# A convolution moved ahead of the step sizes on VectorE, and attention values multiplied by pairs of heads

## The diff under test

In the stage "xbc" VectorE now runs the third convolution, and the low part of slot 4, before it begins on the step sizes; the low parts of slots 4 and 5 move, and ScalarE's copies and sums are put in another order. TensorE's first step of the stage "q" comes after the transposes of the running sums. In the second attention the values of heads h and h + 1 are multiplied together, block by block in turns of the two heads: the first key block (512 columns) in one turn of the loop, the other three (384, 256 and 128 columns) in the next, and those of the last pair behind the loop. The weights get five buffers of their own (AW), and both heads of a pair are copied out (SYH, SYL) after the second of the two turns.

```diff
@@ -220,7 +220,9 @@
         VTOK = at("VTOK", A + 80, [P, NT, D])
         SYH = at("SYH", A + 0, [P, KC, T], F32R)
         SYL = at("SYL", A + 64, [P, KC, T], F32R)
-        EX = [at(f"EX{i}", o, [P, SBC]) for i, o in enumerate((16, 21, 192))]
+        EX = [at(f"EX{i}", o, [P, SBC]) for i, o in enumerate((16, 21))]
+        AW = [at(f"AW{i}", o, [P, SBC]) for i, o in enumerate((192, A + 32, A + 42, A + 37, A + 2))]
+        AW_OF = [4 if h == 2 else h % 4 for h in range(SB_HEADS)]
         EXH = [at(f"EXH{i}", 26 + 5 * i, [P, SBC], F32R) for i in range(2)]
         EXL = [at(f"EXL{i}", 36 + 5 * i, [P, SBC], F32R) for i in range(2)]
 
@@ -746,7 +748,6 @@
             slot(Step(2), "xbc", (hl, hl), midway=step_rows)
             slot(Step(3), "xbc", (hl, hl))
             slot(Step(4), "xbc", (hl, hl), midway=running_sums)
-            slot_step(0, "q", (hl, hl))
             pe.wait_ge(cst_ready, 1)
             for c in range(NT):
                 mm = nc.tensor.transpose(PS[0:64, 7, c * P:(c + 1) * P], CST[:, c, :], IDENT[:])
@@ -796,7 +797,7 @@
                                           XDD[:, c, g * T:(g + 1) * T], start=True, stop=True)
                 mm.then_inc(st_ps, 1)
 
-            for k in range(1, 5):
+            for k in range(5):
                 slot_step(k, "q", (hl, hl))
             pe.wait_ge(xc_ready, COUNT["xbc"] - 1)
             pe.wait_ge(tok_ready, 1)
@@ -1049,24 +1050,30 @@
                                                   start=False, stop=True, skip_group_check=True)
                 mm.then_inc(tri_done, 1)
 
-            def sb_values(h):
-                pb = (h % 2) * 64
-                pe.wait_ge(a_ready, h + 1)
-                if h >= 2:
-                    pe.wait_ge(so_lo, h - 1)
-                for kc in range(NT):
-                    mm = nc.tensor.matmul(PS[pb:pb + 64, 4 * (h % 2) + 3, kc * P:T], VTOK[:, kc, h * 64:h * 64 + 64],
-                                          EX[h % 3][:, SB_OFF[kc]:SB_OFF[kc] + T - kc * P], start=kc == 0,
-                                          stop=True, skip_group_check=True)
-                mm.then_inc(sb_pv, 1)
+            def sb_values(h, kcs):
+                if kcs[0] == 0:
+                    pe.wait_ge(a_ready, h + 2)
+                    if h >= 2:
+                        pe.wait_ge(so_lo, h)
+                for kc in kcs:
+                    for u in range(2):
+                        mm = nc.tensor.matmul(PS[u * 64:u * 64 + 64, 4 * u + 3, kc * P:T],
+                                              VTOK[:, kc, (h + u) * 64:(h + u) * 64 + 64],
+                                              AW[AW_OF[h + u]][:, SB_OFF[kc]:SB_OFF[kc] + T - kc * P], start=kc == 0,
+                                              stop=True, skip_group_check=True)
+                if kcs[-1] == NT - 1:
+                    mm.then_inc(sb_pv, 1)
 
             for i in range(SB_HEADS + 2):
                 if i < SB_HEADS:
                     zs(i)
                 if 1 <= i <= SB_HEADS:
                     tri(i - 1)
-                if i >= 2:
-                    sb_values(i - 2)
+                if i >= 3 and i % 2:
+                    sb_values(i - 3, (0,))
+                if i >= 4 and i % 2 == 0:
+                    sb_values(i - 4, (1, 2, 3))
+            sb_values(SB_HEADS - 2, (1, 2, 3))
             mixed("wo", ((SYH, SYL), (SYH, SYL)), (so_lo, lambda k: max(2 * k + 2, SB_HEADS - 1)))
             feed_forward(1, "wo")
             ln_stats("down1", 1)
@@ -1173,20 +1180,21 @@
             xbc(1)
             tables("natural_log_exp_and_others")
             a(AEXP[:], col("a_log", 0, SSM_HEADS), ACT.Exp).then_inc(aexp_ready, 1)
+            split_hi(Step(0), 1, 4)
+            gate_sums(range(0, 6))
             act.wait_ge(dt_u, 2)
             a(ET[:], ET[:], ACT.Exp).then_inc(dt_e, 1)
             act.wait_ge(dt_w, 1)
             a(LN1[:], W1[:], ACT.Ln).then_inc(dt_l, 1)
-            split_hi(Step(0), 1, 4)
-            gate_sums(range(0, KC))
+            gate_sums(range(6, KC))
             split_hi(Step(0), 1, 5)
             act.wait_ge(dt_x, 1)
             a(DDT[:], DDT[:], ACT.Exp).then_inc(dt_d, 1)
             tables("silu_and_others")
             xbc(2)
+            split_hi(Step(0), 1, 6)
             act.wait_ge(csp_ps, 1)
             a(CSX[0:64], PS[0:64, 7, :], ACT.Copy).then_inc(csx_hi, 1)
-            split_hi(Step(0), 1, 6)
             xbc(3)
             xbc(4)
             tables("exp_and_others")
@@ -1587,28 +1595,30 @@
 
                 flat = PS[:, 4 * (h % 2):4 * (h % 2) + 3, :].rearrange("p b t -> p (b t)")[:, 0:SBC]
                 act.wait_ge(tri_done, h + 1)
-                a(EX[h % 3][:], flat, ACT.Exp).then_inc(a_ready, 1)
+                if h >= 4:
+                    act.wait_ge(sb_pv, (h - 4) // 2 + 1)
+                a(AW[AW_OF[h]][:], flat, ACT.Exp).then_inc(a_ready, 1)
 
             def sb_out_hi(h):
                 pb = (h % 2) * 64
-                act.wait_ge(sb_pv, h + 1)
+                act.wait_ge(sb_pv, h // 2 + 1)
                 a(SYH[pb:pb + 64, h // 2, :], PS[pb:pb + 64, 4 * (h % 2) + 3, :], ACT.Copy).then_inc(so_hi, 1)
 
             for i in range(SB_HEADS + 2):
                 if i < SB_HEADS:
-                    ex = EX[i % 3]
+                    ex = EX[i % 2]
                     flat = PS[:, 4 * (i % 2):4 * (i % 2) + 3, :].rearrange("p b t -> p (b t)")[:, 0:SBC]
                     act.wait_ge(sz_ps, i + 1)
-                    if i >= 3:
-                        act.wait_ge(sb_pv, i - 2)
+                    if i >= 2:
+                        act.wait_ge(sp_lo, 2 * i - 2)
                     own.did(a(ex[:], flat, ACT.Exp))
                     own.settle()
                     for cc in SB_PARTS:
                         a(ex[:, cc], ex[:, cc], ACT.Ln, bias=1.0).then_inc(sz_exp, 1)
                 if 1 <= i <= SB_HEADS:
                     weights(i - 1)
-                if i >= 2:
-                    sb_out_hi(i - 2)
+                for h in (i - 4, i - 3) if i >= 4 and i % 2 == 0 else (i - 3, i - 2) if i == SB_HEADS + 1 else ():
+                    sb_out_hi(h)
             act.wait_ge(so_lo, SB_HEADS)
             load_ple(1)
             mixed("wo", lambda: split_ple_hi(1))
@@ -1754,6 +1764,8 @@
             xbc(Step(1))
             dve.wait_ge(w_lo, 3)
             split_lo(Step(0), 1, 3)
+            xbc(Step(2))
+            split_lo(Step(0), 1, 4)
 
             dve.wait_ge(ut_ps, 1)
             own.did(v.tensor_copy(UT[:], PS[:, 5, 0:SMALL * NT].rearrange("p (c h) -> p c h", c=NT)))
@@ -1765,7 +1777,6 @@
             dve.wait_ge(dt_w, 1)
             own.did(v.tensor_scalar(T0[:], W1[:], -1.0, HALF_ULP, ALU.add, ALU.max))
             own.did(v.tensor_scalar(T1[:], W1[:], 1.0, None, ALU.is_equal))
-            split_lo(Step(0), 1, 4)
             own.settle()
             own.did(v.reciprocal(T0[:], T0[:]))
             own.did(v.tensor_tensor(T1[:], T1[:], ET[:], ALU.mult))
@@ -1784,7 +1795,7 @@
             own.did(v.scalar_tensor_tensor(DA[:, :, S], DT[:, :, S], -1.0,
                                            AEXP[:].unsqueeze(1).to_broadcast([P, NT, SSM_HEADS]), ALU.mult, ALU.mult))
             v.tensor_copy(DA[:, :, SSM_HEADS:24], DT[:, :, 32:SMALL]).then_inc(da_ready, 1)
-            xbc(Step(2))
+            split_lo(Step(0), 1, 5)
 
             dve.wait_ge(cs_ps, 1)
             sums = PS[:, 6, 0:24 * NT].rearrange("p (c h) -> p c h", c=NT)
@@ -1793,7 +1804,6 @@
             v.tensor_copy(CST[:, :, 32:SMALL], sums[:, :, SSM_HEADS:24]).then_inc(cst_ready, 1)
             own.settle()
             v.tensor_tensor(DDT[:], total, CST[:, :, S], ALU.subtract).then_inc(dt_x, 1)
-            split_lo(Step(0), 1, 5)
             dve.wait_ge(dt_d, 1)
             v.tensor_tensor(DDT[:], DDT[:], DT[:, :, S], ALU.mult).then_inc(tok_ready, 1)
             xbc(Step(3))
@@ -2371,8 +2381,7 @@
                         dve.wait_ge(sp_hi, 2 * i + n + 1)
                         v.tensor_tensor(EXL[i % 2][:, cc], ex[:, cc], EXH[i % 2][:, cc].bitcast(F32),
                                         ALU.subtract).then_inc(sp_lo, 1)
-                if i >= 2:
-                    h = i - 2
+                for h in (i - 4, i - 3) if i >= 4 and i % 2 == 0 else (i - 3, i - 2) if i == SB_HEADS + 1 else ():
                     pb = (h % 2) * 64
                     dve.wait_ge(so_hi, h + 1)
                     v.tensor_tensor(SYL[pb:pb + 64, h // 2, :], PS[pb:pb + 64, 4 * (h % 2) + 3, :],
```

## The program it belongs to

```python
# first block: state-space branch
xbc = jax.nn.silu(_causal_depthwise_conv(xbc, conv_w, conv_b))      # 1280 channels, 4 taps
dt = jax.nn.softplus(dt_raw + dt_bias)                              # 16 step sizes per token
a = dt * (-jnp.exp(a_log))
a_cs = jnp.cumsum(a, axis=-1)                                       # within chunks of 128 tokens
decay_states = jnp.exp(a_cs[..., -1:] - a_cs)
...
# second block: attention, 16 heads of 64
z = jnp.einsum('bhqd,bhkd->bhqk', qblk, kh) * scale
log_1m = jnp.where(mask, jax.nn.log_sigmoid(-z), 0.0)
rev = lax.cumsum(log_1m, axis=3, reverse=True)
log_a = jax.nn.log_sigmoid(z) + (rev - log_1m)
a = jnp.where(mask, jnp.exp(log_a), 0.0)
return jnp.einsum('bhqk,bhkd->bhqd', a, vh)
```

## Where the time went without the edit

| | |
|---|---|
| time, median of three runs | 2034.87 us |
| profiled execution: its time, its span | 2034.61 us, 2032.8 us |
| TensorE busy | 1943.8 us, 96% of the span |
| VectorE busy | 1103.3 us, 54% |
| ScalarE busy | 786.1 us, 39% |
| GpSimd busy | 179.4 us, 9% |
| chain that ended last: TensorE, VectorE, ScalarE | 81%, 9%, 5% |

### One profiled run, no edit

The page is one execution under the profiler, slowest core; times in us unless marked ns, Lnnn a source line. Parts: engine busy times, 40 slices in busy tenths (PEclk is TensorE's granted clock), DMA queues, the critical chain, the costliest instruction groups (busy, mean ns, idle before and its releaser), DMA issues.

```text
span 2032.8 us, 23317 instructions
## 1 busy us (share of the span) xinstructions
PE 1943.8 (96%) x9168; PEld 1577.3 (78%) x9168; DVE 1103.3 (54%) x1337; ACT 786.1 (39%) x1014; POOL 179.4 (9%) x128
## 2 busy tenths in 40 slices
PE   6889999999999997999999999899999999999996
PEld 4666788877788886888888888788777888888885
DVE  6775352245435899854555533543566645555434
ACT  5433342245423654452322322543564623223223
POOL 4500000000001454120000000200000200000001
PEclk9899999999999999999999999999899999999998
DMA  9211223211132112112232233232002122322321
GB/s 382 69 57 51 95 83 103 103 54 48 66 103 83 63 63 93 63 63 85 101 103 84 102 105 112 74 101 96 12 1 73 63 88 98 103 86 99 110 97 63
DMA packets 26443, 177.72 MB, mean 87 GB/s; under 512 B 2817, under 2 KB 4993, under 8 KB 5890
## 3 DMA queue, kind: packets, MB, share of 16 engines
q1 hardware_dynamic: 24784, 167.24, 23.9%
q10 hardware_dynamic: 1586, 9.44, 1.2%
HBM read 174.58 MB, written 2.10 MB: 87 GB/s over the span
## 4 chain that ended last, share of the span: by engine, by line
PE 81%; DVE 9%; ACT 5%; issue 3%; DMA 1%; POOL 0%; DVEq 0%; ACTq 0%
PE PS L556 22%; PE PS L558 22%; PE PS L557 22%; DVE PS L2082 3%; PE PS L1048 2%; PE PS L1058 2%; PE PS L624 1%; PE PS L623 1%; PE PS L622 1%; DMA RAW<-w 1%; PE PS L917 1%; PE PS L898 1%; ACT X L1457 1%; DVE XC L1741 1%; DVE WL L1647 1%
## 5 line engine op out<-in xcount | busy, mean ns | idle before, releaser
L556 PE MATMUL PS<-H,WH 128*128 128x512 f32 (+1 forms) x1616 | 626.0, 387 | 37.3 <-DVE XC L1741 12.7
L557 PE MATMUL PS<-L,WH 128*128 128x512 f32 (+1 forms) x1616 | 618.0, 382 | 0.0
L558 PE MATMUL PS<-H,WL 128*128 128x512 f32 (+1 forms) x1616 | 618.0, 382 | 0.0
L1647 DVE TENSOR_TENSOR WL<-RAW,WH 128x2048 fp32r<-128x2048 f32 x136 | 315.1, 2317 | 268.7 <-ACT WH L1088 264.4
L556 PEld LDWEIGHTS PS<-H,WH 128*128 128x128 f32 x1616 | 306.0, 189 | 105.6 <-issue 24.9
L1088 ACT ACTIVATE WH<-RAW 128x2048 fp32r<-128x2048 f32 x144 | 274.6, 1908 | 220.2 <-PE PS L558 182.4
L558 PEld LDWEIGHTS PS<-H,WL 128*128 128x128 f32 x1616 | 305.7, 189 | 59.3
L557 PEld LDWEIGHTS PS<-L,WH 128*128 128x128 f32 x1616 | 306.0, 189 | 57.7 <-issue 0.8
L442 POOL TENSOR_TENSOR L<-X,H 128x512 fp32r<-128x512 f32 x32 | 44.7, 1404 | 1339.8 <-ACT H L1459 761.2
L1528 ACT ACTIVATE TT<-TT 128x512 f32<-128x512 f32 x44 | 27.8, 632 | 310.4 <-DVE TT L2311 310.4
L556 PE MATMUL PS<-FH,WH 128*128 128x512 f32 (+1 forms) x376 | 142.8, 380 | 0.0
(11 more groups left out here) (346 smaller groups left out, 2643.1 us busy)
## 6 DMA issues: line engine op xcount, KB each, us to landing
RAW<-w SPq DMA_DIRECT2D x148, 1024.0 KB, 4.9
ADA<-w_ada ACTq DMA_DIRECT2D x4, 1024.0 KB, 24.1
ADA<-w_ada SPq DMA_DIRECT2D x4, 1024.0 KB, 22.6
GA<-w_gate SPq DMA_DIRECT2D x1, 4096.0 KB, 19.5
PWR<-w_ple ACTq DMA_DIRECT2D x2, 1024.0 KB, 4.9
out<-X SPq DMA_DIRECT2D x8, 256.0 KB, 2.1
X<-x_t SPq DMA_DIRECT2D x2, 512.0 KB, 6.3
X<-x_t ACTq DMA_DIRECT2D x2, 512.0 KB, 7.3
```

The costliest lines, as they stand in the source:

```text
L556: nc.tensor.matmul(ps, wh, xh, start=start, stop=False, skip_group_check=skip)
L557: nc.tensor.matmul(ps, wh, xl, start=False, stop=False, skip_group_check=skip)
L558: return nc.tensor.matmul(ps, wl, xh, start=False, stop=stop, skip_group_check=skip)
L1647: v.tensor_tensor(WL[:, p], RAW[:, p], WH[:, p].bitcast(F32), ALU.subtract).then_inc(w_lo, 1)
```

## Timing with the edit

The edit saved 1.2% of the run time.

| | before | after |
|---|---|---|
| time, median | 2034.09 us (4 runs, 2031.65 to 2035.59) | 2009.43 us (4 runs, 2007.58 to 2012.99) |
| ratio | | 0.9882, 95% interval 0.9863 to 0.9901 |
| profiled execution: time, span | 2034.61, 2032.8 us | 2007.70, 2005.8 us |
| TensorE, VectorE, ScalarE busy | 1943.8, 1103.3, 786.1 us | 1924.5, 1097.2, 786.3 us |

A forecast was written before the change was run, and what follows sets the result against it. TensorE was taken to bound both places: 15 us from the state-space set-up and net 10 us from the attention, together 25 us, gave 2034.9 - 25 = 2010 us, 8 times in 10 between 2002 and 2019 us.

The forecast's parts named there:

- Both mechanisms: Set-up: early third convolution frees the fifth slot's banks, 15 us; second attention: values of two heads overlap, net 10 us.
- The convolution's early place: State-space set-up: third convolution first removes the 9.4 us wait and shortens later ones; 8 to 17 us, likeliest 15 us.
- The pairs: Second attention: 512-column turn needs about 1.0 us, other blocks about 1.6 us; 11 us over 14 turns, net 10 us.
- end of the loop: Behind the attention loop: last two heads copied out together, output projection waits some 1.5 us, leaving net 10 us.
- The forecast for the later waits: State-space set-up: TensorE's 3.3 us convolution wait and 3.0 us XDD wait each shrink to about 1 us.
- the clock: State-space set-up: slow first matmuls behind each wait (0.77 us) largely go too, some 2 us.
- What had been feared: Set-up: later step sizes stall the running sums as long as the fifth slot waited; with non-overlapping pairs, about 2037 us.
- the forecast without the overlap: Second attention: if the halves do not overlap, only the set-up gain is left, about 2021 us.
- The forecast's floor: Attention turn: ScalarE's weights end at 1477.18 us, 0.95 us before next scores; a turn loses 0.95 or 0.7 us.
- the forecast of 10 us: Second attention: about 0.8 us over 14 turns, 11 us, less the wait behind the loop: net 10 us.

The follow-up runs named there:

- the convolution's part alone: Kernel before plus only the state-space set-up edits (third convolution first, moved low parts, ScalarE's order, later "q" step), second attention unchanged: 2013.74 us, ratio 0.9899.

## Looking back

### Why the prediction was right, and which of its terms were off

The forecast was 2010 us and the kernel took 2009.4 us, 24.7 us less. The main cause is two gains on TensorE, which sets the time in both places. The third convolution, run ahead of the step sizes, frees the PSUM banks of the fifth weight slot in time: TensorE waited 9.4 us ahead of that slot before and does not wait there after. Put back alone, it costs 12.0 us. And the values of two heads, multiplied into different halves of the PSUM partitions, overlap: 1.08 us in place of 1.93 us for the 512-column products of a pair; without the overlap the kernel takes 14.3 us more. Both mechanisms were forecast. That the total came within 1 us of the forecast is in part luck, since errors in its terms cancelled.

**The convolution's early place: as forecast, and larger than its sum.** The forecast was that the third convolution ahead of the step sizes frees PSUM before the fifth weight slot is due. With it put back alone, the kernel took 2021.4 us in place of 2009.4 us, and TensorE again waited 10.0 us ahead of that slot. The forecast for the later waits was 3.3 and 3.0 us shrinking to about 1 us each; they measured 2.1 and 0.7 us. The term that was too small was the clock: 2 us were set down for slow products behind the waits. The stage ended 17.8 us earlier, of which 12.9 us are waits and about 5 us the products that had run at 0.43 us and not at 0.23 us. The forecast was 15 us. What had been feared, that later step sizes would stall the running sums, did not come: they were ready at 83.2 us, 1.1 us later than before, and TensorE began the sums at 83.7 us without a wait. Some 1.3 us were given back near 800 us, where the granted clock was lower after (0.75 and 0.88 in two stretches of 14 us, 0.80 and 0.96 before), so 16.4 us arrive at the second attention.

**The pairs: mechanism right, end of the loop undersized.** The forecast read from the states product (two 512-column products in 1.01 us) that products into PSUM partitions 0 to 63 and 64 to 127 overlap. The pair of 512-column products took 1.08 us. With both heads in one half and nothing else changed it took 1.93 us, the turns came back to the 7.04 us mean of before, and the kernel took 2023.7 us; the forecast without the overlap had been 2021 us. The Trainium skill, "TensorE: Matmul & The Clock Gate", Part 3 (Packing small matmuls), states that small products at different tile positions run at the same time in one array, and that the column position follows the partition where the PSUM output starts; this case agrees, with 1.08 against 1.93 us. "TensorEngine Tiling (Array Packing)" of the Trainium skill, Theoretical Speedup, puts it at up to 2 times for 64 columns; the 512-column pair reached 1.93 / 1.08 = 1.8 times, and the blocks of 384 to 128 columns 2.80 / 1.52 = 1.8 times.

The forecast's floor, that the next scores wait until ScalarE has taken the weights out of PSUM, was also there: in the turn with the 512-column pair TensorE waits 0.32 us for ScalarE. A turn lost 0.87 us on average (0.8 us was forecast), over the 12 turns between head 3 and head 15 10.4 us. The first turns gained about 0.9 us more.

The step that was wrong is the end of the loop. The forecast had one wait of 1.5 us ahead of the output projection, and it measured 1.5 us. It missed a second: the last pair may write its PSUM halves only after the pair before it has been copied out, two copies on ScalarE and two on VectorE. In the loop the scores and sums of a turn hide that; behind the last scores nothing does. The waits, in TensorE's timeline of the kernel after:

```profile
1513.75 1.52 PE L1060 MATMUL PS<-AW,VTOK 128*64 128x384 f32 x12
...
1515.31 1.21 ACT L1605 ACTIVATE SYH<-PS 64x512 fp32r<-64x512 f32 x2 [0.22 <-PE PS L1060]
1515.93 1.41 DVE L2387 TENSOR_TENSOR SYL<-PS,SYH 64x512 fp32r<-64x512 f32 x2 [3.16 <-ACT SYH L1605]
...
1517.49 2.38 PE L1060 MATMUL PS<-AW,VTOK 128*64 128x512 f32 x16 [2.23 <-DVE SYL L2387]
...
1521.35 0.47 PE L558 MATMUL PS<-SYH,WH 128*128 128x512 f32 x1 [1.49 <-DVE SYL L2387]
```

From the last scores to the projection it is 16.98 us against 13.80 us before: 3.2 us lost, where about 1 us was reckoned. With both heads in one half the same end takes 22.21 us. So the pairs alone are worth 8.2 us by the trace (7.2 us by the medians, 2027.7 against 2034.9 us) and not 10 us.

**Not forecast at all: the clock at the start of the attention.** With the convolution's part alone, the unchanged attention took 116.03 us against 120.98 us. Its opening waits are the same 2.0 and 1.3 us; only the granted clock behind them differs (1.00 against 0.50). In the trace of the kernel after, this gave about 2.3 us. So the 10.5 us of its attention are 10.4 us of steady turns, 0.9 us and 2.3 us of first turns, less 3.2 us at the end; the forecast of 10 us was met because the clock made up for the end of the loop. That is luck: what decides the clock there is open, and one traced execution of each kernel cannot tell whether it comes with the kernel or with the execution.

### What to carry to other kernels

When two small products use at most 64 stationary columns each, send their outputs to different halves of the PSUM partitions and issue them next to each other; then look at what becomes the floor of the turn, and at what the longer hand-over costs behind the last one. Give the work that frees a PSUM bank precedence over work whose result is needed half a slot later, and count a removed wait of TensorE with the half-clock products behind it: here 12.9 us of waits were worth 17.8 us. Before a stage is credited with a gain, compare it with the same stage in a kernel that changes only something ahead of it: here the clock and the start of the program moved unchanged stages by 1 to 5 us, as much as some of the terms.

### What the runs showed of the hardware that had not been expected

- TensorE's clock behind one and the same pair of short waits (2.0 and 1.3 us) was 0.50 in one kernel and 1.00 in another whose only difference lies 1300 us earlier, and this moved 5.0 us. What decides between the two was not tried. In the kernel after it was between them: up to the scores of head 3 it took 19.48 us, where those two took 22.71 and 17.75 us.
- Waits well under 1 us can have slow products behind them too: behind waits of 0.6, 0.7 and 0.7 us near 515 us, eight products took 2.42 us in the kernel before and 4.06 us in the one with the convolution put back; in the stretches of 10 us that hold them the granted clock was 1.00 before, and 0.93 and 0.90 in the other.
- VectorE operations of 160 elements took 2.0 to 2.5 us while GpSimd multiplied in SBUF and 0.25 us behind it, and the subtraction for a low part 4.49 us in place of 2.3 us; convolutions with a PSUM source were not slowed. The Trainium skill, "SBUF — State Buffer", in the section "SBUF: two separate sides", says that GpSimd and certain VectorE operations take a shared port pair as an exclusive lock for a whole instruction. The rows fit: the small operations take nearly as long as one multiplication of GpSimd (21.04 us for eight before, 2.6 us each).
